# A decoder trunk: sample tokens projected as two parts side by side, turns one piece later, norm weights loaded as rows, and the last norm's squares summed on TensorE

## The edit

Group B's samples: ScalarE first copies the hi parts and the lo parts of the 64 sample tokens side by side into one stationary operand of 128 columns. One product of it with w_hi gives hi times w_hi in the bank's lower 64 rows and lo times w_hi in its upper 64, and a second product, of the 64 hi columns with w_lo, is added to the lower rows. At the section's end ScalarE copies the lower rows to SBUF, VectorE adds them to the upper rows in PSUM during the next section's first piece, and ScalarE copies the sum out. The turns of the rotated tiles move from the third to the fourth piece of the next section. The norm weights come in as rows of 128 by way of the SyncE queue and are turned on TensorE, and dummy matmuls of ones stand before and between the first transposes. ScalarE and VectorE round the first weight piece one step earlier. In the last norm the last tile's sum goes into TensorE directly, most squares are summed on TensorE, dummy matmuls stand ahead of them, the square root's table is opened earlier, and the output halves are finished in the other order. Two separate counters become links of an existing chain.

```diff
 
+FIRST_WARM = 12
+
+
+def warm(T, pe, n, bank=NORM_BANK):
+
+    for _ in range(n):
+        pe.matmul(T.ps[:, bank, 0:P], T.ones[:, :], T.ones[:, :], start=True, stop=True)
+
...
-    def tensor(self, pe, moved):
+    def add(self, pool, d, res):
+
+        if d < KT - 1:
+            super().add(pool, d, res)
+
+    def tensor(self, pe, moved, res):
         T = self.T
-        pe.wait_ge(T.acc_added.h, self.added + KT - 1)
+        pe.wait_ge(T.acc_added.h, self.added + KT - 2)
+        pe.matmul(self.ps, T.ones[:, :], self.acc, start=True, stop=False)
+        warm(T, pe, 2, 7)
+        pe.wait_ge(T.res_done.h, res + KT)
+        pe.matmul(self.ps, T.ones[:, :], self.x(KT - 1), start=False, stop=True).then_inc(T.sum_done.h, 1)
         for sem, value in zip(T.y_moved, moved):
             pe.wait_ge(sem.h, value)
-        pe.matmul(self.ps, T.ones[:, :], self.acc, start=True, stop=True).then_inc(T.sum_done.h, 1)
-        pe.wait_ge(T.sq_added.h, self.sq_added + 3)
-        pe.wait_ge(T.halves_added.h, 3)
-        for i, t in enumerate(self.g.tiles):
-            m = P if t < PT else NS
-            for acc in (self.acc2, self.acc):
-                mm = pe.matmul(self.var_ps[0:m, i:i + 1], acc[:, i * P:i * P + m], T.ones[:, 0:1], start=(acc is self.acc2),
-                               stop=(acc is self.acc))
+        warm(T, pe, 6, 7)
+        first = True
+        for k in (SUMMED, SUMMED + 1, SUMMED + 2, None, *range(SUMMED + 3, KT)):
+            if k is None:
+                pe.wait_ge(T.sq_added.h, self.sq_added + SUMMED - 1)
+            else:
+                pe.wait_ge(T.squared.h, self.squared + k + 1)
+            squares = self.acc2 if k is None else self.sq[:, k, :]
+            for i, t in enumerate(self.g.tiles):
+                m = P if t < PT else NS
+                mm = pe.matmul(self.var_ps[0:m, i:i + 1], squares[:, i * P:i * P + m], T.ones[:, 0:1], start=first,
+                               stop=(k == KT - 1), skip_group_check=True)
+                first = False
         mm.then_inc(T.var_done.h, 1)
...
+        for q in (1, 0):
+            for sem, value in ((T.normed, self.normed + (4 if q else KT - SCALED)), (T.scaled, 0 if q else SCALED)):
+                if value:
+                    pe.wait_ge(sem.h, value)
...
-        for k in range(1, 4):
+        for k in range(1, SUMMED):
+    def open_table(self, act):
+
+        act.activation(self.by_row[:, 0:1], self.eps, ACT.Sqrt)
...
-        for k in range(4):
+        for k in range(SCALED):
...
-        for k in range(5, KT):
+        for k in (*range(4, KT), *range(SCALED, 4)):
             dve.wait_ge(T.squared.h, self.squared + k + 1)
-            if k > 5:
-                dve.wait_ge(T.halves_added.h, k - 5)
-            dve.tensor_tensor(self.acc, self.sq[:, 4, :] if k == 5 else self.acc, self.sq[:, k, :], ALU.add)\
-               .then_inc(T.halves_added.h, 1)
-        for k in range(4, KT):
             dve.tensor_scalar(self.x(k), self.x(k), self.gain(k), None, ALU.mult).then_inc(T.normed.h, 1)
...
-        for n, (t, q, m) in enumerate(self.places):
-            cols, i = slice(q * 512, (q + 1) * 512), t - self.g.tiles[0]
-            dve.wait_ge(T.y_turned.h, turned + q + 1)
-            dve.scalar_tensor_tensor(rows[0:m, t, cols], T.ps[0:m, self.bank(n), :], self.by_row[0:m, i:i + 1],
+        for i, n in enumerate(self.order):
+            t, q, m = self.places[n]
+            cols, of = slice(q * 512, (q + 1) * 512), t - self.g.tiles[0]
+            dve.wait_ge(T.y_turned.h, turned + (1 if q else 2))
+            dve.scalar_tensor_tensor(rows[0:m, t, cols], T.ps[0:m, self.bank(n), :], self.by_row[0:m, of:of + 1],
...
                 yield s, q, self.u + j * SECTION_PIECES + q, j, self.sections[j - 1] if j else None
+
+
+def sample_tokens(T):
+
+    return T.h_hi.rearrange("p f n -> p (f n)")[:, 0:KT * P].rearrange("p (k n) -> p k n", k=KT)
+
+
+def sample_rests(T):
+
+
+    return T.prod[NS:P, :, :].rearrange("p a n -> p (a n)")[:, 0:MIX]
 
...
+                    both, own = sample_tokens(T)[:, kk], sample_tokens(T)[:, kk, 0:NS]
+                    if kk == 0:
+                        pe.matmul(out, both, w_hi, start=True, stop=False, skip_group_check=True)
+                        mm = pe.matmul(out[0:NS], own, w_lo, start=False, stop=False, skip_group_check=True)
+                    else:
+                        pe.matmul(out[0:NS], own, w_lo, start=False, stop=False, skip_group_check=True)
+                        mm = pe.matmul(out, both, w_hi, start=False, stop=(kk == KT - 1), skip_group_check=True)
+                    continue
                 pe.matmul(out, x_hi, w_hi, start=(kk == 0), stop=False)
                 pe.matmul(out, x_hi, w_lo, start=False, stop=False)
                 mm = pe.matmul(out, x_lo, w_hi, start=False, stop=(kk == KT - 1))
...
-        if q == 2 and prior in R.nth:
+        if q == 3 and prior in R.nth:
             turn(prior)
         yield
...
-               .then_inc(T.staged.h, 1)
+            out = T.ps[:, T.banks[R.o + n * j + i], 0:MIX]
+            if t == PT:
+                act.activation(sample_rests(T), out[0:NS], ACT.Copy).then_inc(T.rests_moved.h, 1)
+                continue
+            act.activation(dst, out, ACT.Silu if s == G_B else ACT.Copy).then_inc(T.staged.h, 1)
+
+    def empty_samples(s, j):
+        dst = (M.va[PT] if s == V_A else M.vb[R.g][:, n - 1] if s == V_B else M.gb[R.g][:, n - 1] if s == G_B
+               else M.stage[:, n - 1])
+        act.wait_ge(T.rests_added.h, R.rests + j + 1)
+        act.activation(dst[NS:P], T.ps[NS:P, T.banks[R.o + n * j + n - 1], 0:MIX],
+                       ACT.Silu if s == G_B else ACT.Copy).then_inc(T.staged.h, 1)
 
...
+    if PT in R.tiles:
+        act.wait_ge(T.w_used.h, R.u)
+        if R.x_ready is not None:
+            act.wait_ge(T.x_ready.h, R.x_ready + KT)
+        for i, src in enumerate((T.x_hi, T.x_lo)):
+            act.activation(sample_tokens(T)[:, :, i * NS:(i + 1) * NS], src[:, :, SEQ:NT], ACT.Copy)\
+               .then_inc(T.samples_copied.h, 1)
     for s, q, u, j, prior in R.steps():
         round_piece(T, act, u + LEAD)
-        if q == 2 and prior in R.nth:
-            move(prior)
+        if q == 0 and j > 0 and PT in R.tiles:
+            empty_samples(prior, j - 1)
         if q == 3:
             empty(s, u, j)
-        yield
+        if q == 3 and prior in R.nth:
+            move(prior)
+        yield
+    if PT in R.tiles:
+        empty_samples(s, j)
 
 
...
@@ -1055,38 +1130,49 @@
 
     def rotate(s, i, j):
         t, r = R.tiles[i], n * R.nth[s] + i
+        at = slice(NS if t == PT else 0, P)
...
         last.then_inc(T.roped.h, 1)
         dve.wait_ge(T.roped.h, R.roped + r + 1)
 
+    def add_rests(j):
+        out = T.ps[NS:P, T.banks[R.o + n * j + n - 1], 0:MIX]
+        dve.wait_ge(T.rests_moved.h, R.rests + j + 1)
+        dve.tensor_tensor(out, out, sample_rests(T), ALU.add).then_inc(T.rests_added.h, 1)
+
     dve.wait_ge(T.tables.h, 64)
     for s, q, u, j, prior in R.steps():
+        if q == 0 and j > 0 and PT in R.tiles:
+            add_rests(j - 1)
         if prior in R.nth and q < 2:
             for i in range(n):
                 if i // 2 == q:
                     rotate(prior, i, j - 1)
         yield
+    if PT in R.tiles:
+        add_rests(j)
 
 
...
     def load(self, q):
         I = self.I
+        for r, name in enumerate(("ln_g", "ln_b")):
+            q.dma_start(self.gain_rows[0:NORMS, r, :], I[name].rearrange("l r (k p) -> (l r k) p", p=P))\
+             .then_inc(self.T.ln_loaded.h, 16)
         for r, name in enumerate(("s5_lam_re", "s5_lam_im")):
             q.dma_start(self.rows[0:GPAIRS, r, :], I[name][0].rearrange("(a s) p -> a (s p)", s=2))\
              .then_inc(self.loaded.h, 16)
...
+        pe.wait_ge(T.ln_loaded.h, 32)
+        for r in range(2):
+            pe.transpose(T.ps[:, NORM_BANK, 2 * P + r * NORMS:2 * P + (r + 1) * NORMS], self.gain_rows[0:NORMS, r, :],
+                         T.ident[0:NORMS, 0:NORMS])
         for r in range(3):
             pe.transpose(T.ps[:, NORM_BANK, r * GPAIRS:(r + 1) * GPAIRS], self.rows[0:GPAIRS, r, :], T.ident[0:GPAIRS, 0:GPAIRS])
         pe.transpose(T.ps[0:GH, NORM_BANK, P:P + GROUPS], self.skip_rows[0:GROUPS, :], T.ident[0:GROUPS, 0:GROUPS])\
...
         dve.tensor_copy(S.skip[:, :], T.ps[0:GH, NORM_BANK, P:P + GROUPS]).then_inc(self.placed.h, 1)
+        turned = T.ps[:, NORM_BANK, 2 * P:2 * P + 2 * NORMS].rearrange("p (g r k) -> p g r k", g=2, k=KT)
+        dve.tensor_scalar(T.ln_gain[:, :, :], turned[:, 0], math.sqrt(D_MODEL), None, ALU.mult).then_inc(T.const_ready.h, 1)
...
+            pe.wait_ge(T.const_ready.h, 1)
+            warm(T, pe, FIRST_WARM)
             pe.wait_ge(T.const_loaded.h, 16)
-            run(load_tensor(T, pe, A, rows, turned[A]))
+            for _ in load_tensor(T, pe, A, rows, turned[A]):
+                warm(T, pe, 2)
```

(87 more changed lines are left out.)

3 lines of the change are left out of this document (removed).

## The program it belongs to

```python
# each layer: x <- LN(alpha*x + 0.5*SwiGLU(x)); x <- LN(alpha*x + Mix(x)); x <- LN(alpha*x + 0.5*SwiGLU(x))
def layer_norm(x, g, b):
    mu = jnp.mean(xf, -1, keepdims=True)
    var = jnp.mean(jnp.square(xf - mu), -1, keepdims=True)
    y = (xf - mu) * lax.rsqrt(var + LN_EPS) * g.astype(jnp.float32) + b.astype(jnp.float32)
...
def ab_project(x, pos, w_in):                      # the mix of the first layer
    qa, ka, va, qb, kb, vb, gb = jnp.split(x @ w_in, 7, axis=-1)      # 1024 -> 7 x 512
    return (rope(heads(qa), pos), rope(heads(ka), pos), heads(va),
            rope(heads(qb), pos), rope(heads(kb), pos), heads(vb), gb)
```

## Where the time went without the edit

| what | value |
|---|---|
| median of three runs | 2473.53 us (2472.99 to 2474.01) |
| profiled execution, its span | 2471.69 us, 2470.0 us |
| busy share of PE, DVE, ACT, POOL | 96%, 66%, 44%, 19% |
| projection matmuls (L1004, L1005, L1006) | 280 each, 111.6, 109.6 and 109.6 us busy |
| rounding of a piece (L256 ACT), mean | 1035 ns |
| PE idle before the turns (L987) until DVE's rotation (L1077) | 8.4 us, 5 times |
| PE idle in the first 120 us: for x tiles, w_lo, x_lo | 7.2 us, 3.8 us (longest 2.9), 2.9 us |
| last PE product of the trunk to the end of the span | 2450.03 to 2470.0 us |
| last addition of POOL (L530), on the chain's tail | 0.87 us |
| granted PE clock, 2440 to 2450, 2450 to 2458, 2458 to 2462 us | 1.00, 0.75, 0.50 |

### Its profile

One profiled execution on the slowest core, in us unless ns is written; L12 is line 12 of the kernel. 1 busy time (PEld: TensorE's weight loads), 2 busy tenths in 40 slices (PEclk: granted clock), 3 DMA queues, 4 the chain that ended last, 5 costly groups with the idle time before them and its releaser, 6 DMA issues.

```text
span 2470.0 us, 46567 instructions
## 1 busy us (share of the span) xinstructions
PE 2366.2 (96%) x18943; PEld 2252.9 (91%) x18943; DVE 1622.1 (66%) x2539; ACT 1081.8 (44%) x1633; POOL 465.0 (19%) x535
## 2 busy tenths in 40 slices
PE   7989999999899999999999999999999999999998
PEld 6988998999789777888999999999999998999997
DVE  4796776666675656678677476477556594487555
ACT  3433344433554433452454534554333537354332
POOL 4896720000300022200202001031002010221001
PEclk9999999999999999999999999999999999999998
DMA  8667776445345798544565555555554566554553
GB/s 176 174 173 205 196 194 193 136 116 146 111 148 177 239 308 259 147 131 121 170 180 163 171 161 184 177 166 145 155 153 138 189 184 212 156 164 145 152 147 106
DMA packets 676422, 417.85 MB, mean 169 GB/s; under 512 B 31570, under 2 KB 639698, under 8 KB 676210
## 3 DMA queue, kind: packets, MB, share of 16 engines
q1 hardware_dynamic: 669682, 394.51, 55.3%
q0 software_dynamic: 6528, 20.37, 2.7%
HBM read 396.04 MB, written 18.78 MB: 168 GB/s over the span
## 4 chain that ended last, share of the span: by engine, by line
PE 76%; DVE 13%; ACT 4%; issue 3%; DMA 2%; SPq 1%; POOL 1%; DVEq 0%; ACTq 0%; POOLq 0%
PE ps L270 21%; PE ps L272 20%; PE ps L271 20%; DVE w_lo L265 4%; PE ps L1004 2%; PE ps L1006 2%; PE ps L1005 2%; ACT w_hi L256 2%; PE ps L2410 1%; DMA w_raw<-in_ffn_w_up 1%; DVE h_lo L467 1%; DVE x L557 1%; PE ps L1742 1%; PE ps L1165 1%; PE ps L2393 1%
## 5 line engine op out<-in xcount | busy, mean ns | idle before, releaser
L265 DVE TENSOR_TENSOR w_lo<-w_raw,w_hi 128x1024 fp32r<-128x1024 f32 (+1 forms) x648 | 826.8, 1280 | 612.1 <-ACT w_hi L256 608.9
L270 PE MATMUL ps<-x_hi,w_hi 128*128 128x256 f32 (+1 forms) x3200 | 970.4, 303 | 32.3 <-DVE w_lo L265 18.9
L271 PE MATMUL ps<-x_lo,w_hi 128*128 128x256 f32 (+1 forms) x3200 | 955.3, 299 | 0.0
L272 PE MATMUL ps<-x_hi,w_lo 128*128 128x256 f32 (+1 forms) x3200 | 955.1, 298 | 0.0
L256 ACT ACTIVATE w_hi<-w_raw 128x1024 fp32r<-128x1024 f32 (+1 forms) x648 | 670.3, 1035 | 582.2 <-PE ps L272 419.1
L270 PEld LDWEIGHTS ps<-x_hi,w_hi 128*128 128x128 f32 x3200 | 615.8, 192 | 50.8 <-DVE w_lo L265 35.0
L271 PEld LDWEIGHTS ps<-x_lo,w_hi 128*128 128x128 f32 x3200 | 616.0, 192 | 1.1 <-issue 0.2
L272 PEld LDWEIGHTS ps<-x_hi,w_lo 128*128 128x128 f32 x3200 | 615.6, 192 | 0.0
L270 PE MATMUL ps<-h_hi,w_hi 128*128 128x256 f32 (+1 forms) x1408 | 423.2, 301 | 14.4 <-DVE w_lo L265 10.9
L271 PE MATMUL ps<-h_lo,w_hi 128*128 128x256 f32 (+1 forms) x1408 | 414.6, 294 | 0.0
L272 PE MATMUL ps<-h_hi,w_lo 128*128 128x256 f32 (+1 forms) x1408 | 414.6, 294 | 0.0
(11 more groups left out here) (281 smaller groups left out, 2137.7 us busy)
## 6 DMA issues: line engine op xcount, KB each, us to landing
w_raw<-in_ffn_w_gate SPq DMA_DIRECT2D x176, 512.0 KB, 4.3
w_raw<-in_ffn_w_up SPq DMA_DIRECT2D x176, 512.0 KB, 3.9
w_raw<-in_ffn_w_down SPq DMA_DIRECT2D x128, 512.0 KB, 3.9
w_raw<-in_w_in_ab SPq DMA_DIRECT2D x56, 512.0 KB, 3.8
w_raw<-in_ffn_w_down SPq DMA_DIRECT2D x64, 384.0 KB, 3.3
arena<-in_cache_k SPq DMA_DIRECT2D x64, 256.0 KB, 5.1
arena<-in_cache_v POOLq DMA_DIRECT2D x64, 256.0 KB, 5.0
w_raw<-in_w_out_ab SPq DMA_DIRECT2D x16, 512.0 KB, 3.8
```

Source lines behind the costliest of these rows:

```text
L265: dve.tensor_tensor(T.w_lo[:, u % RING, 0:n], T.w_raw[:, u % RAW, 0:n], T.w_hi[:, u % RING, 0:n].bitcast(F32), ALU.subtract).then_inc(T.w_ ...
L270: pe.matmul(out, w_hi, m_hi, start=first, stop=False)
L271: pe.matmul(out, w_hi, m_lo, start=False, stop=False)
L272: return pe.matmul(out, w_lo, m_hi, start=False, stop=last)
```

## A guess before measuring

TensorE was taken to bound nearly the whole run. From 2473.5 us, -10 us in the projections, -5 us at the start and -3 us in the tail gave 2455.5 us; 2456 us was expected, between 2447 and 2466.

## Measured

Run time stayed within half a per cent, up by 0.24%.

The changed kernel is slower: 2478.19 us (median of 20 runs, 2475.04 to 2480.43) against 2473.19 us (20 runs, 2466.77 to 2477.07), a ratio of 1.0024 with a 95% interval of 1.0017 to 1.0031.

The account below looks back on a forecast made before the run.

Parts of the forecast that it names:

- the projections: Group B's projection stages: fewer matmuls and a later turn, less the samples' new hand-over, together -10 us.
- The matmuls left out: Projection stages: the sample tile takes two products per contraction tile, not three; 56 matmuls at 0.23 us fewer, -12.9 us.
- The hand-over: Section transitions: samples' bank free 4.4 us after section end, prompt tiles cover 2.8 us; 1.6 us at five transitions, +8 us.
- The later turn: Projection stages: turning one piece later lets the rotation finish, where TensorE waited 8.4 us; -5 us.
- The start and the tail: Start: norm weights as 512-byte rows stop delaying first weights, -5 us; tail: clock kept up, earlier sums, one addition fewer, -3 us.
- The way to a slower kernel that the forecast named: TensorE waits out 4.4 us at five transitions and both stage ends, 31 us; about 2491 us; chance of slower 0.03.

## Afterwards

### Why the prediction was wrong

The forecast was 2456 us, from -10 us in the projections (-12.9 us of matmuls left out, -5 us from turning later, +8 us for the samples' hand-over), -5 us at the start and -3 us in the tail. The kernel took 2478.19 us. **The main cause: TensorE waits for the samples' PSUM bank at the beginning of each next section.** A sample product that opens a section waited up to 3.42 us, 9.4 us in all, until ScalarE's copy, VectorE's addition and ScalarE's second copy had emptied the bank. Giving the samples two banks of their own took the kernel from 0.24% slower than before to 0.26% faster (2465.86 against 2473.37 us), 12.4 us. Putting the old projection back gave the same 0.26% (2467.43 us), and the changed projection alone, put into the kernel before, cost 0.48% (2484.28 us, 11.9 us). So the projections came out at +12 us instead of -10 us: some 12 us of it is the saving that didn't come, 5 us the later turn, and 4 us the hand-over's price.

- *The matmuls left out, -12.9 us: the step that failed.* The count was right (784 instead of 840), and so was the distance of 0.23 us. But the forecast took every product left out of TensorE's list to be time saved. With the hand-over out of the way (own banks, turns at their old place) the kernel took 2466.51 us (ratio 0.9972, 0.9959 to 0.9984), with the old projection 2467.43 us (0.9974, 0.9963 to 0.9984): about 1 us of the 12.9 is seen, give or take some 4 us by the two intervals. The rest came back as waits and slower products: in the profiled executions of these two kernels TensorE stood idle in the three stages for 14.2 us against 6.6 us, and products that started more than 0.23 us apart cost 6.7 us against 5.1 us. The waits were for the rotated tiles (8.1 us in the last stage, 3.8 us with the old projection) and for the copies of the sample tokens (2.1 us in B's first stage), neither of them counted against this saving in the forecast. That VectorE was simply full isn't shown: over the whole last stage it was busy for 49.25 of 73.4 us before and 50.54 of 70.5 us with own banks, but its work comes in bunches, 17.21 and 19.34 of 20 us in the middle.
- *The hand-over, +8 us.* As a sum of waits this was nearly right: 3.42 and 1.10 us in one stage, 3.42, 1.10 and 0.37 us in the other, 9.4 us. Only the spread was off: the two first waits, where no turns stand in between, were twice the forecast 1.6 us, since the bank came free 6.1 us after the section's end and not 4.4 us. Four squares of the other group's norm stood ahead in ScalarE's list (1.34 us), and the rest took 1.74 us and not 1.23 us. The price in time, 12.4 us, is larger than the waits. By the profiles own banks took away 6.0 us of idle time (9.4 us of waits, less 3.4 us that came in elsewhere) and 5.5 us of products that had started more than 0.23 us apart: behind the long wait TensorE ran at half clock (granted 0.51), and 13 matmuls cost 2.7 us more. Dummy matmuls in the wait kept the clock up, but the kernel with them took 2477.91 us (ratio 1.0016, 1.0004 to 1.0028), which is not clear of the changed kernel's. What the clock alone cost therefore stays open.
- *The later turn, -5 us.* It didn't come, and 5 us weren't there to win: TensorE's matmuls had waited 3.9 us for the rotation, and the forecast's 8.4 us count the weight loads' waits beside them, mostly the same idle time twice. Those 3.9 us, in the last stage, became 3.9 us of waiting for the moves, and group A's projection, which has no samples, lost 2.8 us. With the turns put back into the changed kernel, the time stayed at 1.0024 (1.0013 to 1.0035), and beside the own banks at 0.9972 (0.9959 to 0.9984) against 0.9974: a wait of one list was exchanged for a wait of another.
- *The start and the tail, -5 and -3 us.* Right together: with the old projection they won 6.4 us (interval of the ratio 0.9963 to 0.9984, 4 to 9 us). By the profile the tail gave 1.0 us of it (20.0 to 19.0 us from the last product to the end) and not 3, since the squares' sums took 36 passes instead of 12 and the clock was at 0.61 from 2466 us; the rest came at the start: 120 us into its profile the changed kernel was 5.6 us ahead, 5.1 us with the old projection. TensorE's first waits for w_lo and x_lo, 2.9 us each, were gone or 0.4 us. Part of the lead is clock, which the forecast didn't count there: the first products started 0.12 us apart at a granted clock of 1.00, and 0.21 us apart at 0.57 before. Which of the start's edits won what wasn't tried.

The way to a slower kernel that the forecast named, TensorE waiting out the hand-over, was the right one, with a price too high (31 us) and a chance too low (0.03).

Two things stay open. The profiled execution of the changed kernel lost 3.8 us more in the stage of the samples' attention and 2.1 us near 1950 us; the other kernels' profiles lose or win between -2.3 and +1.6 us in that attention stage without a pattern that follows an edit, and the times of one kernel spread over 5 to 13 us, so these aren't put down to the change.

### What to carry to other kernels

Where a result passes through two engines and back before its buffer is free, write down everything that stands ahead of each link in those engines' lists, other tasks' work too, and compare with the time that the consumer can fill; if it is longer, a second buffer can be worth more than the work saved (12.4 us here against some 1 us). And work taken off the busiest engine becomes time only where the results that it waits for come earlier too: here 56 products less, 12.9 us of TensorE's list, came back for the most part, as 7.6 us more of waiting and 1.6 us of slower products by the profiles, and about 1 us (give or take 4) was left in the measured time.

### What the runs showed of the hardware

- TensorE's granted clock was 0.51 right after a wait of 3.42 us, and 1.00 in 1017 to 1022 us of the kernel that filled the wait with dummies. The Trainium skill (TensorE: Matmul & The Clock Gate, "What's actually happening") says that "the default state is throttled, and activity releases the throttle"; the trace agrees, 0.51 against 1.00.
- The rest L266 of a piece took 1.74 us instead of its median of 1.23 us while GpSimd's additions ran (1019.38 to 1023.54 us), in the middle of the hand-over. The Trainium skill (SBUF — State Buffer, "SBUF: two separate sides") says that a VectorE operation with two SBUF inputs and a GpSimd operation that reads SBUF share a pair of ports under an exclusive lock, which the one that starts first holds for its whole instruction. The trace agrees: in the changed kernel's profile the 424 rests of this size with no GpSimd instruction beside them took 1.23 us at most, and the 31 that lay wholly beside such instructions 1.76 us in the median.
- Half the partitions save nothing on VectorE: the rotation's multiplication (L1138) took 0.69 us on 64 x 512 as on 128 x 512, so turning only the samples' own rows freed none of its time.
